# Row sums and gates in four column groups, and the key heads' stages moved forward in a hybrid encoder block on eight cores

## Chip, cores and metric
The kernel runs on one Trainium2 chip (trn2) as one program on 8 cores; core c computes the output of tokens 128c to 128c+127 and all that these need. The metric is the device time in microseconds of the slowest core, the median of some executions.

## What is computed
One layer over x (1024 tokens, width 1024), all in float32:

```
h = rmsnorm(x) * g_mix;  proj = h @ w_in
  -> A: q|k|v (8 heads of 64)   B: q|k|v (4 heads of 128)   z   beta,decay (4+4)   gates (2 x 1024)
A: each chunk of 64 attends itself and the 8 chunks before, with a bias by distance
B: q,k,v = silu(causal depthwise conv of width 4); q,k L2-normed
   beta = sigmoid(.);  g = -exp(a_log) * softplus(decay + dt_bias);  gc = cumsum(g)
   (I + tril(beta * k k^T * exp(gc_i - gc_j)))^-1 per chunk, then a scan of the state over chunks
   o = rmsnorm(o) * silu(z)
x += (sigmoid(ga) * (yA @ Wa) + sigmoid(gb) * (yB @ Wb)) @ w_out
x += swiglu(rmsnorm(x)) ;  x += sigmoid(rmsnorm(x) @ Wg) * (p @ Wp) ;  out = rmsnorm(x)
```

The change touches the row sums of x^2 (for the first rmsnorm), the 8 columns of beta and decay ("small gates"), and the order of mixer B's work on the keys.

## The kernel before
Every core gets the tokens up to its own, right-aligned in a window of 1024. Each large product is made of three passes of rounded operands: a float32 operand is split in a high part (ACT, a copy that rounds, `make_hi`, L577) and a low part (VectorE, the difference, `make_lo`, L581); hi*hi, hi*lo and lo*hi are summed in PSUM. The weights come as 136 blocks of 512 KB on SyncE's queue (L669) into `raw` buffers.

**The head.** x comes transposed, as 8 tiles x_sb[:, k] of 128 features x 1024 tokens. ACT writes the high parts (L741, L742) and squares most of the tiles (L735), VectorE the low parts (L1013, L1016) and the other squares (L1019). TensorE multiplies tile k with the first weight block: three jobs, the first conv feature for tokens 0-383, 384-703 and 704-1023 (`piece`, L1372, L1399). The row sums are products of all-ones weights with squares (`add_sums`, L1388), ahead of which VectorE adds the squares up in pairs (L1024), so that four pairs of 512-column products are left. Then the small gates are multiplied: 16 times three products with the rounded weights `wg`, padded to 128 columns (`gates`, L1379 to L1381). ACT makes rstd of the sums, 512 columns at a time (L751, L753).

**The steps.** From here on each engine follows the same list of steps (`stages`, `STAGES`, `PIECES`), written by hand. In a step, an engine first does its part of the stages put there, in their order, and then: TensorE multiplies the pieces of that step (8 pieces of a job, 24 products); VectorE empties the banks of the jobs that ended in this step (`empty`), with the convolution's four taps after the last third of a feature (`taps`, L1038, L1041), and makes the low part of a weight block when one is due; ACT makes the high parts. Steps 0 to 20 multiply jobs 3 to 23 (features 5, 6, 7 of the keys, then four of the values; three jobs a feature, of 384, 320 and 320 tokens), steps 21 to 28 attention's values in 10 half-blocks each two steps, step 29 and on the rest. There are four banks for the conv jobs. A wait at the head of a step holds back everything behind it on that engine.

The stages of steps 0 to 28, by name:
- rows, cols, decay, rates, cum, ends, gc: the small gates, scaled by rstd (L1108), turned to token rows (L1444, L1446), put through softplus (VectorE L1111 to L1121, ACT L789 to L793), made g (L1124 to L1130), summed up over tokens (TensorE L1450, L1451) and turned (L1454). ACT stores gc and POOL adds it by DMA to the masks in `aT_all` (L684).
- silu n: ACT's silu of conv feature n (L761; it needs another table than the logarithms and exponentials, L714).
- tok h: TensorE turns key head h to token rows in `one2` (L1465), once its silu is made and head h-1's kdec is done; ACT squares and sums it and makes its norm (L814 to L819). kdec h: VectorE scales it (L1139 to L1144).
- kk h: the Gram products of head h in `pair_b` (L1475); for h > 0 they wait for `aT_made` of head h-1, because they overwrite that bank. prep h: ACT's eight exponentials of decays (L828; they wait for kdec h), then VectorE multiplies by the Gram products (L1150, L1151), which makes `aT_made`. diag h: POOL copies the diagonal blocks by DMA (L689).
- inv, solve, back: VectorE turns the 32x32 diagonal blocks (L1156), inverts them row by row in 30 steps of two instructions (L1167, L1170; dealt out over SOLVES stages) and turns the result into `Tc` and `TTc` (L1174, L1175).
Step 29 begins with n32, TensorE's products with Tc (L1487), and step 30 with u32 (L1497, L1499): products of 32x32 matrices, three for each of 8 matrices in a round, whose operands and results stand on different groups of 32 partitions.

Before, the silus stand at steps 6, 6, 11, 11, 17, 17, 19, 22; tok at 7, 9, 12, 14, with kdec and kk one step later, prep two and diag three; inv at 18; solves at 19 to 27; back at 28.

## Time and profile before

| | us |
|---|---|
| median of 3 runs | 501.22 (501.01 to 501.42) |
| the profiled execution | 500.45 |
| its span on the slowest core (5) | 498.3 (others 491.8 to 496.4) |
| TensorE, VectorE, ACT busy | 442.7, 344.5, 262.0 |
| rstd on 512 columns: Ln, Exp | 0.69, 0.63 |
| one silu of 128x1024 | 1.05 |
| the cols products, L1444 and L1446 | 52.70 to 54.96 |
| VectorE's decay stage, L1111 to L1121 | 61.79 to 63.50 |
| DMA, issue to landing: weights, gc rows, one diagonal copy | 9.7, 16.1, 2.3 |

The page gives busy times of each engine, the chain that ended last, and what each engine waited for. Windows of the span give the clock granted to TensorE (1.00 is 2.4 GHz, 0.50 is 1.2 GHz).

### The profile page before, as it was taken

The numbers are of one execution on the slowest core, as the hardware profiler recorded it, in microseconds if no ns is written. First come the engines' busy times: TensorE is split into PE (matmuls) and PEld (weight loads), VectorE is DVE, ScalarE is ACT, GpSimd is POOL, SyncE is SP. The second block draws the span as 40 slices with busy tenths as digits, with TensorE's granted clock in tenths as the row PEclk, the third lists the DMA queues.
The fourth block names the chain that finished last, engine by engine and source line by source line (L and its number), as shares of the span: only waits on it lengthen the run. The fifth ranks groups of instructions, "written<-read, shape, count | busy, mean of one in ns | idle before, by whom it ended". The sixth has DMA issues, their size and how long they took to land.

```text
span 498.3 us, 7309 instructions; the slowest of 8 cores (491.8 to 498.3 us)
## 1 busy us (share of the span) xinstructions
PE 442.7 (89%) x2764; PEld 380.4 (76%) x2764; DVE 344.5 (69%) x529; ACT 262.0 (53%) x457; POOL 21.7 (4%) x47
## 2 busy tenths in 40 slices
PE   0899989899998859998979999998889899999783
PEld 0768989899996649997979777787666688887572
DVE  2785256766788874255565777658798899878883
ACT  3932016575511144432121679666478787767676
POOL 0000001032100014100000000000000000000000
PEclk9979899999999987999799999999999999999987
DMA  7861017321110221242725299957999999999931
GB/s 200 290 203 51 1 43 154 102 64 54 28 33 37 85 69 61 85 133 81 199 68 157 72 289 330 322 172 213 325 307 279 315 311 337 331 317 328 326 124 42
DMA packets 24226, 86.41 MB, mean 173 GB/s; under 512 B 2784, under 2 KB 3072, under 8 KB 23808
## 3 DMA queue, kind: packets, MB, share of 16 engines
q1 hardware_dynamic: 21312, 76.37, 47.6%
q10 hardware_dynamic: 2096, 6.96, 4.8%
q0 software_dynamic: 784, 2.62, 2.7%
q8 instruction: 22, 0.36, 0.3%
q14 instruction: 12, 0.10, 0.1%
HBM read 84.88 MB, written 0.54 MB: 171 GB/s over the span
## 4 chain that ended last, share of the span: by engine, by line
PE 59%; DVE 18%; DMA 11%; ACT 5%; DVEq 4%; issue 3%; ACTq 0%; SPq 0%
PE acc L1372 13%; DMA raw<-blocks 9%; PE acc L1575 9%; PE pair_a L1372 6%; PE acc L1358 5%; PE one L1418 4%; DVE w L581 3%; DVE kvb L1041 3%; PE acc L1366 2%; DMA x_sb<-x_t 2%; PE pair_a L1434 2%; DVE Y L1170 2%; DVE solved L1167 2%; PE pair_b L1388 2%; PE one L1615 2%
## 5 line engine op out<-in xcount | busy, mean ns | idle before, releaser
L577 ACT ACTIVATE w<-raw 128x1024 fp32r<-128x1024 f32 x66 | 68.2, 1055 | 52.1 <-DMA raw<-blocks 45.1
L581 DVE TENSOR_TENSOR w<-raw,w 128x1024 fp32r<-128x1024 f32 x66 | 79.1, 1218 | 12.3 <-ACT w L577 9.2
L1372 PE MATMUL acc<-h_new,w 128*128 128x320 f32 x376 | 69.1, 338 | 6.2 <-DVE w L581 6.2
L581 DVE TENSOR_TENSOR wl<-raw,wl 128x1024 fp32r<-128x1024 f32 x54 | 64.1, 1220 | 6.7 <-ACT wl L577 6.6
L1372 PEld LDWEIGHTS acc<-h_new,w 128*128 128x128 f32 x376 | 63.0, 210 | 6.8 <-DVE w L581 6.6
L577 ACT ACTIVATE wl<-raw 128x1024 fp32r<-128x1024 f32 x54 | 54.7, 1056 | 8.7 <-DMA raw<-blocks 8.1
L1575 PE MATMUL acc<-wl,hT 128*128 128x512 f32 x204 | 50.4, 396 | 0.6 <-DVE wl L581 0.5
L1575 PEld LDWEIGHTS acc<-wl,hT 128*128 128x128 f32 x204 | 38.0, 190 | 10.4 <-DVE wl L581 1.4
L1041 DVE SCALAR_TENSOR_TENSOR kvb<-convin,params,kvb 128x1024 f32<-128x1024 f32 x24 | 30.8, 1284 | 1.8
L1372 PE MATMUL pair_a<-h_new,w 128*128 128x320 f32 x184 | 30.4, 315 | 0.0
L1372 PEld LDWEIGHTS pair_a<-h_new,w 128*128 128x128 f32 x184 | 28.3, 192 | 0.0
L1358 PE MATMUL acc<-w,h_new 128*128 128x512 f32 x96 | 24.9, 401 | 3.8 <-DVE w L581 3.8
L1575 PE MATMUL acc<-w,hT 128*128 128x512 f32 x108 | 26.4, 393 | 0.5 <-DVE w L581 0.5
L1575 PEld LDWEIGHTS acc<-w,hT 128*128 128x128 f32 x108 | 20.2, 188 | 5.3 <-DVE w L581 0.9
L1358 PEld LDWEIGHTS acc<-w,h_new 128*128 128x128 f32 x96 | 17.4, 188 | 8.8 <-DVE w L581 5.3
L1060 DVE TENSOR_TENSOR convin<-acc,rstd 128x320 f32<-128x320 f32 (+1 forms) x12 | 6.1, 511 | 24.9 <-PE acc L1372 17.3
L1372 PE MATMUL acc<-h_old,w 128*128 128x384 f32 x88 | 18.8, 357 | 2.8 <-DVE h_new L1016 2.8
L1064 DVE TENSOR_TENSOR ka<-acc,rstd 128x320 f32<-128x320 f32 x8 | 3.9, 491 | 24.5 <-PE acc L1372 24.5
L714 ACT ACT_TABLE_LOAD x13 | 16.7, 1283 | 7.3 <-PE pair_b L1557 3.9
L1575 PE MATMUL pair_b<-wl,hidT 128*128 128x512 f32 x78 | 20.1, 403 | 0.0
L1358 PE MATMUL acc<-h_new 128*128 128x512 f32 x72 | 19.0, 403 | 1.1 <-DVE h_new L581 1.1
L581 DVE TENSOR_TENSOR h_new<-raw,h_new 128x1024 fp32r<-128x1024 f32 x16 | 19.1, 1217 | 0.0
(260 smaller groups left out, 807.0 us busy)
## 6 DMA issues: line engine op xcount, KB each, us to landing
raw<-blocks SPq DMA_DIRECT2D x136, 512.0 KB, 9.7
x_sb<-x_t SPq DMA_DIRECT2D x8, 512.0 KB, 12.7
bias<-bias ACTq DMA_DIRECT2D x4, 640.0 KB, 7.8
aT_all<-masks ACTq DMA_DIRECT2D x1, 2048.0 KB, 11.2
aT_all<-gc_rows POOLq DMA_DIRECT2D x1, 2048.0 KB, 16.1
gains<-gains ACTq DMA_DIRECT2D x1, 1536.0 KB, 13.5
Lc<-aT_all POOLq DMA_DIRECT2D x16, 32.0 KB, 2.3
x_res<-x_own ACTq DMA_DIRECT2D x1, 512.0 KB, 6.6
```

Of the source, the lines that this page charges most:

```text
L577: nc.scalar.activation(w_part(n, 0), raw_block(n), ACT.Copy).then_inc(hi_made, 1)
L581: nc.vector.tensor_tensor(w_part(n, 1), raw_block(n), w_part(n, 0).bitcast(f32), ALU.subtract).then_inc(lo_made, 1)
L714: nc.scalar.preload_act_table_set(name)
L1041: last = STT(dst, moved(buf, s), tap(f, CONV - 1 - s), dst, ALU.mult, ALU.add)
L1167: TTs(step_of, X[:, k + 1:, k:k + 1].to_broadcast([P, rest, k]), Y[:, k:k + 1, 0:k].to_broadcast([P, rest, k]), ALU.mult)
L1170: TTs(Y[:, k + 1:, 0:k], Y[:, k + 1:, 0:k], step_of, ALU.subtract)
L1358: last = mm(bank_of(j), h_new[:, a, k, window(job.tokens)], w_columns(n, b, part), start=(first and a + b == 0), stop=(end and a == 1))
L1366: last = mm(both, w[0], h_new[:, :, k, window(job.tokens)], start=first, stop=end)
L1372: last = mm(bank_of(j)[:, :job.width], w_part(n, a)[:, part * P:(part + 1) * P], h, start=(first and a + b == 0), stop=(end and a == 1))
L1388: last = mm(pair_b[:, half_of(half)], first_ones[:, :], sq[k][:, half_of(half)], start=(k == 0), stop=(k == KT - 1))
L1418: last = mm(out[:, h, :], left(h), right(h), start=True, stop=True)
L1575: last = mm(out, x[a][:, k, :], w_columns(n, b, part), start=(begins and i == 0 and a + b == 0), stop=(ends and i == len(pieces) - 1 and a ...
```

## The change
- Row sums: no additions on VectorE. For each k, four products of 256 columns with 32 columns of ones, each onto its own quarter of the partitions of `pair_b`. VectorE squares tiles 1, 3 and 5, ACT the others.
- Small gates: in float32 from x_sb itself, with `wg` = weights times gain on 32 columns, four products per k onto the quarters of `one[0]`. Both are made within the loop over k.
- rstd is made on [128, 256] (`rs`), spread to all partitions by four products (`widen`, in step 0 after two pieces), and copied by ACT. The rows are scaled with `rs` before that. cols takes four products and reads `rs`.
- Seven products with ones ahead of the head, into a bank that isn't in use yet. POOL sets `spread_row` for them and for widen.
- The second weight block is loaded ahead of x tile 6 and not of tile 1. `gc_t` has another place.
- The taps of the first feature are made in the decay stage, after its own instructions. kdec gets a drain.
- The small gates' stages, silus, tok, kk, prep, diag and inv get other steps, and kk is no longer tied to tok. The solve is dealt out over 11 stages (17 to 27). back stays at 28, and so does all from there on.

```diff
-SOLVES = 9
+SOLVES = 11
 SOLVE_STEPS = [range(1 + 30 * n // SOLVES, 1 + 30 * (n + 1) // SOLVES) for n in range(SOLVES)]
-TOK_STEPS = (7, 9, 12, 14)
-INVERSE0 = 18
-LEVELS0 = INVERSE0 + SOLVES + 2
+SILU_STEPS = (3, 4, 7, 10, 13, 16, 19, 22)
+TOK_STEPS = (4, 6, 8, 11)
+KK_STEPS = (9, 10, 12, 13)
+INVERSE0 = 16
+LEVELS0 = 29
 RECURSION0 = LEVELS0 + 3
     def put(step, name, n=0):
         at.setdefault(step, []).append((name, n))
-    put(0, "rows")
     put(1, "cols")
-    put(2, "decay")
-    put(3, "rates")
-    put(4, "cum")
-    put(5, "ends")
-    put(5, "gc")
-    for n, step in enumerate((6, 6, 11, 11, 17, 17, 19, 22)):
+    put(1, "decay")
+    put(2, "rates")
+    put(2, "cum")
+    put(3, "ends")
+    put(3, "gc")
+    for n, step in enumerate(SILU_STEPS):
         put(step, "silu", n)
     for h, step in enumerate(TOK_STEPS):
         put(step, "tok", h)
         put(step + 1, "kdec", h)
-        put(step + 1, "kk", h)
-        put(step + 2, "prep", h)
-        put(step + 3, "diag", h)
+    for h, step in enumerate(KK_STEPS):
+        put(step, "kk", h)
+        put(step + 1, "prep", h)
+        put(step + 2, "diag", h)
     put(INVERSE0, "inv")
     for n in range(SOLVES):
         put(INVERSE0 + 1 + n, "solve", n)
...
         x_sb = at("x_sb", [P, KT, S], f32, 64 * K)
         sq = [at(f"sq{k}", [P, S], f32, (96 + 4 * k) * K) for k in range(KT)]
-        SQUARES_BY_DVE = (3, 5)
-        SQUARE_SUMS = {3: (0, 1, 2), 4: (2, 3, 3), 5: (0, 2, 3), 6: (4, 5, 4)}
-        bd_rows = at("bd_rows", [16, S], f32, 144 * K)
-        wg = at("wg", [P, KT, P], f32r, 148 * K)
-        first_ones = at("first_ones", [P, P], f32, 152 * K)
-        gc_t = at("gc_t", [MATS, P], f32, 153 * K)
+        SQUARES_BY_DVE = (1, 3, 5)
+        QUARTER = S // 4
+        bd_rows = at("bd_rows", [P, QUARTER], f32, 144 * K)
+        rs = at("rs", [P, QUARTER], f32, 145 * K)
+        wg = at("wg", [P, KT, SUB], f32, 148 * K)
+        first_ones = at("first_ones", [P, SUB], f32, 149 * K)
+        spread_row = at("spread_row", [P, 4, P], f32, 150 * K)
+        gc_t = at("gc_t", [MATS, P], f32, 203 * K)
         rstd = at("rstd", [P, S], f32, 160 * K)
...
         def _(sp):
             sp.dma_start(params[:, :], params_d).then_inc(params_loaded, 16)
             for k in range(KT):
-                if k < EARLY_RAW:
-                    sp.dma_start(raw[k][:, :], blocks[k]).then_inc(raw_loaded[k], 16)
+                if k in (0, KT - 2):
+                    n = 0 if k == 0 else 1
+                    sp.dma_start(raw[n][:, :], blocks[n]).then_inc(raw_loaded[n], 16)
                 sp.dma_start(x_sb[:, k, :], x_t[k]).then_inc(x_loaded[k], 16)
             sp.dma_start(consts[:, :], consts_d).then_inc(consts_loaded, 16)
             for n in RAW_ORDER:
...
         @block.gpsimd
         def _(pool):
             g = nc.gpsimd
+            g.memset(spread_row[:, :, :], 0.0)
+            pool.drain()
+            for q in range(4):
+                last = g.memset(spread_row[SUB * q:SUB * q + 1, q, :], 1.0)
+            last.then_inc(row_made, 1)
             for step in range(ATTENTION0):
                 for name, n in STAGES[step]:
...
             act.dma_start(aT_all[:, :, :].rearrange("p (a m) i -> p a (m i)", m=MASKS),
                           masks_d.unsqueeze(1).to_broadcast([P, MATS // MASKS, MASKS * P])).then_inc(masks_loaded, 16)
             act.wait_ge(sum_ready, 1)
+            A(rs[:, :], pair_b[:, 0:QUARTER], ACT.Ln, bias=eps_col, scale=1.0 / D)
+            act.drain()
+            A(rs[:, :], rs[:, :], ACT.Exp, scale=-0.5).then_inc(rs_made, 1)
             for c in range(2):
-                A(rstd[:, half_of(c)], pair_b[:, half_of(c)], ACT.Ln, bias=eps_col, scale=1.0 / D)
-                act.drain()
-                A(rstd[:, half_of(c)], rstd[:, half_of(c)], ACT.Exp, scale=-0.5).then_inc(rstd_made, 1)
+                act.wait_ge(wide_ready, c + 1)
+                A(rstd[:, half_of(c)], pair_b[:, half_of(c)], ACT.Copy).then_inc(rstd_made, 1)
             def silu(n):
...
             TTs, STT, TS = V.tensor_tensor, V.scalar_tensor_tensor, V.tensor_scalar
             ahead = Ahead(lambda n: make_lo(dve, n))
-            V.memset(wg[:, :, :].bitcast(f32), 0.0).then_inc(wg_zeroed, 1)
-            V.memset(first_ones[:, :], 1.0)
+            V.memset(wg[:, :, :], 0.0)
+            V.memset(first_ones[:, :], 1.0).then_inc(ones_made, 1)
             dve.wait_ge(params_loaded, 16)
-            dve.wait_ge(wg_hi, 1)
-            TTs(wg[:, :, 8:16], params[:, P_G8:].rearrange("p (k c) -> p k c", c=8), wg[:, :, 0:8].bitcast(f32), ALU.subtract
-                ).then_inc(wg_made, 1)
+            dve.drain()
+            TTs(wg[:, :, 0:8], params[:, P_G8:].rearrange("p (k c) -> p k c", c=8),
+                params[:, P_GMIX:P_GMIX + KT].unsqueeze(2).to_broadcast([P, KT, 8]), ALU.mult).then_inc(wg_made, 1)
             ahead.to(0)
             for k in range(KT):
                 STT(h_new[:, 1, k, :], x_sb[:, k, OLD:S], gain, h_new[:, 0, k, :].bitcast(f32), ALU.mult, ALU.subtract
                     ).then_inc(h_lo_made, 1)
                 if k in SQUARES_BY_DVE:
-                    TTs(sq[k][:, :], x_sb[:, k, :], x_sb[:, k, :], ALU.mult)
-                if k in SQUARE_SUMS:
-                    a, b, by_act = SQUARE_SUMS[k]
-                    dve.drain()
-                    dve.wait_ge(sq_act, by_act)
-                    TTs(sq[a][:, :], sq[a][:, :], sq[b][:, :], ALU.add).then_inc(sq_added, 1)
+                    TTs(sq[k][:, :], x_sb[:, k, :], x_sb[:, k, :], ALU.mult).then_inc(sq_dve, 1)
             ahead.to(EARLY_W - 1)
             def tap(f, w):
...
                     TTs(buf[:, PAD + job.tokens[0]:PAD + job.tokens[1]], src, norm, ALU.mult).then_inc(emptied_dve, 1)
-                    if job.tokens[1] == S:
+                    if job.tokens[1] == S and j >= FIRST_JOBS:
                         taps(buf, f).then_inc(conv_made, 1)
                 elif job.kind == "key":
...
                         TTs(dst, dst, norm, ALU.mult)
                         taps_of_query(qb[:, f, :], dst, FEATS + f).then_inc(conv_made, 1)
+            dve.wait_ge(rs_made, 1)
+            dve.wait_ge(g8_ready, 1)
+            TTs(bd_rows[:, :], one[0][:, 0:QUARTER], rs[:, :], ALU.mult).then_inc(rows_made, 1)
+            for buf in convin:
+                V.memset(buf[:, 0:PAD], 0.0)
             for j in range(FIRST_JOBS):
                 if j < 2:
                     dve.wait_ge(rstd_made, j + 1)
-                if j == 0:
-                    for buf in convin:
-                        V.memset(buf[:, 0:PAD], 0.0)
                 empty(j)
             def biased(h):
...
                 for name, n in STAGES[step]:
-                    if name == "rows":
-                        dve.wait_ge(g8_ready, 1)
-                        TTs(bd_rows[:, :], one2[0:16, :], rstd[0:16, :], ALU.mult).then_inc(rows_made, 1)
                     if name == "decay":
                         dve.wait_ge(cols_ready, 1)
-                        V.tensor_copy(gates8[:, :], one[0][:, 0:64])
-                        V.tensor_copy(rstd_cols[:, :], one[0][:, 64:104])
-                        TS(half_own[:, :], one[0][:, 96:104], 0.5, None, ALU.mult).then_inc(cols_read, 1)
+                        V.tensor_copy(gates8[:, :], cols_ps[:, 0:8 * TILES])
+                        V.tensor_copy(rstd_cols[:, :], cols_ps[:, 8 * TILES:9 * TILES])
+                        TS(half_own[:, 0:1], cols_ps[:, 9 * TILES - 1:9 * TILES], 0.5, None, ALU.mult).then_inc(cols_read, 1)
                         dve.drain()
                         bias4 = params[:, P_DTB:P_DTB + 4].unsqueeze(1).to_broadcast([P, TILES, 4])
                         TTs(raw_d, raw_d, bias4, ALU.add)
                         TS(b4, raw_d, -1.0, None, ALU.mult)
                         dve.drain()
                         TTs(raw_d, raw_d, b4, ALU.max).then_inc(decay_in, 1)
+                        taps(convin[JOBS[0].feature % 2], JOBS[0].feature).then_inc(conv_made, 1)
                     if name == "rates":
                         dve.wait_ge(decay_ln, 1)
                         TS(beta[:, :], sp_a[:, :], 1.0, None, ALU.add)
                     if name == "kdec":
                         dve.wait_ge(gc_done, 1)
                         dve.wait_ge(r_made, n + 1)
...
                                   start=(first and a + b == 0), stop=(end and a == 1))
                 marked(last, j, i)
-            def gates(k, a):
-                first, end = k + a == 0, k == KT - 1 and a == 1
-                mm(one2[:, 0:OLD], wg[:, k, :], h_old[a][:, k, :], start=first, stop=False)
-                mm(one2[:, OLD:BANK], wg[:, k, :], h_new[:, a, k, 0:BANK - OLD], start=False, stop=end)
-                return mm(one2[:, BANK:S], wg[:, k, :], h_new[:, a, k, BANK - OLD:], start=first, stop=end)
-            def add_sums(k, added, by_act):
-                pe.wait_ge(sq_added, added)
-                pe.wait_ge(sq_act, by_act)
-                for half in range(2):
-                    last = mm(pair_b[:, half_of(half)], first_ones[:, :], sq[k][:, half_of(half)], start=(k == 0), stop=(k == KT - 1))
+            def gates(k):
+                for q in range(4):
+                    last = mm(one[0][quarter(q), 0:QUARTER], wg[:, k, :], x_sb[:, k, q * QUARTER:(q + 1) * QUARTER],
+                              start=(k == 0), stop=(k == KT - 1))
+                return last
+            def add_sums(k):
+                by_dve = sum(1 for n in SQUARES_BY_DVE if n <= k)
+                if k in SQUARES_BY_DVE:
+                    pe.wait_ge(sq_dve, by_dve)
+                else:
+                    pe.wait_ge(sq_act, k + 1 - by_dve)
+                for q in range(4):
+                    last = mm(pair_b[quarter(q), 0:QUARTER], first_ones[:, :], sq[k][:, q * QUARTER:(q + 1) * QUARTER],
+                              start=(k == 0), stop=(k == KT - 1))
                 if k == KT - 1:
                     last.then_inc(sum_ready, 1)
+            def widen():
+                pe.wait_ge(rs_made, 1)
+                for q in range(4):
+                    last = mm(pair_b[:, q * QUARTER:(q + 1) * QUARTER], spread_row[:, q, :], rs[:, :], start=True, stop=True)
+                    if q % 2:
+                        last.then_inc(wide_ready, 1)
+            pe.wait_ge(ones_made, 1)
+            pe.wait_ge(row_made, 1)
+            for n in range(7):
+                mm(banks[3][0:SUB, 0:QUARTER], first_ones[:, :], spread_row[:, 0:2, :], start=True, stop=True)
             for k in range(KT):
                 for j in range(FIRST_JOBS):
                 pe.wait_ge(h_lo_made, 2 * k + 2)
                 for j in range(FIRST_JOBS):
                     piece(j, k, FIRST_LO)
-                if k == 5:
-                    add_sums(0, 3, 0)
-                if k == 6:
-                    add_sums(4, 4, 0)
-            add_sums(6, 4, 5)
-            add_sums(7, 4, 6)
-            pe.wait_ge(wg_made, 1)
-            for k in range(KT):
-                for a in range(2):
-                    last = gates(k, a)
+                if k == 0:
+                    pe.wait_ge(wg_made, 1)
+                last = gates(k)
+                if k:
+                    add_sums(k - 1)
+            add_sums(KT - 1)
             last.then_inc(g8_ready, 1)
             def heads(out, left, right, ready):
                         pe.wait_ge(consts_loaded, 16)
                         pe.wait_ge(rows_made, 1)
-                        for t in range(TILES):
-                            mm(one[0][:, t * 8:(t + 1) * 8], bd_rows[:, tile_of(t)], fold, start=True, stop=True)
-                        for t in range(WINDOW // P):
-                            last = tr(one[0][:, 64 + 8 * t:72 + 8 * t], rstd[0:8, OLD + t * P:OLD + (t + 1) * P], ident[0:8, 0:8])
+                        by_tile = cols_ps[:, 0:8 * TILES].rearrange("p (q u c) -> p u q c", u=2, c=8)
+                        of_rs = cols_ps[:, 8 * TILES:9 * TILES].rearrange("p (q u) -> p u q", u=2)
+                        for u in range(2):
+                            mm(by_tile[:, u], bd_rows[:, tile_of(u)], fold.rearrange("p (q c) -> p q c", c=8), start=True, stop=True)
+                            last = mm(of_rs[:, u], rs[:, tile_of(u)], own_row, start=True, stop=True)
                         last.then_inc(cols_ready, 1)
                     if name == "cum":
                         pe.wait_ge(g_made, 1)
...
                     if name == "score":
                         scores(0)
                 for j, i in PIECES[step]:
+                    if step == 0 and i == 2:
+                        widen()
                     piece(j, i)
             def stream(name, x, out, start=0, end=None, begins=True, ends=True):
...
```

## Rows read from the trace of the kernel before

**Rows 1.** The page, chain that ended last: share of the span by engine.
```profile
PE 59%; DVE 18%; DMA 11%; ACT 5%; DVEq 4%; issue 3%; ACTq 0%; SPq 0%
```
**Rows 2.** Windows: from:to, length, busy (instructions) of each engine, PEclk, DMA share, GB/s.
```profile
340.00:480.00 140.00, 128.52 (x566) 100.46 (x566) 121.11 (x131) 98.94 (x122) 0.00 (x0) 0.99 0.97 312
```
**Rows 3.** Timeline, TensorE in the head: start, us, line, tile, shapes, count.
```profile
11.67 0.66 PE L1399 MATMUL acc<-h_old,w 128*128 128x384 f32 x1 [11.67 <-ACT h_old L741]
...
34.92 0.74 PE L1399 MATMUL acc<-h_old,w 128*128 128x384 f32 x1
...
36.72 3.60 PE L1388 MATMUL pair_b<-sq,first_ones 128*128 128x512 f32 x8
...
39.76 0.74 PE L1379 MATMUL one<-h_old,wg 128*128 128x384 f32 x1
...
48.42 4.35 PE L1372 MATMUL pair_a<-h_old,w 128*128 128x384 f32 x24
```
**Rows 4.** Waits: engine, tile, line, whom it waited for: us in total, times, longest.
```profile
PE acc L1358 <- DVE w L581: 3.1, 2, 2.4
PE one L1450 <- DVE g_log L1130: 2.0, 1, 2.0
PE pair_b L1475 <- DVE aT_all L1151: 1.6, 1, 1.6
PE pair_a L1487 <- DVE TTc L1175: 5.6, 1, 5.6
```
**Rows 5.** Timeline, u32 products of a round, the first and the last.
```profile
188.40 0.26 PE L1497 MATMUL pair_a<-TTc,Ns 32*32 32x32 f32 x1
...
189.23 0.24 PE L1497 MATMUL pair_a<-TTc,Ns 32*32 32x32 f32 x1
```
**Rows 6.** Windows, TensorE's clock (PEclk, third from the end) after waits.
```profile
55.90:59.00 3.10, 3.10 (x14) 3.10 (x13) 0.00 (x0) 0.00 (x0) 0.00 (x0) 0.50 0.02 5
160.60:163.00 2.40, 0.04 (x1) 0.00 (x0) 2.24 (x4) 0.00 (x0) 0.00 (x0) 1.00 0.00 0
...
182.00:192.00 10.00, 8.36 (x106) 8.01 (x107) 5.66 (x10) 3.99 (x7) 5.26 (x14) 0.50 0.17 54
```
**Rows 7.** Groups by line, VectorE, 11 to 33 us: count | busy us, mean ns | idle before.
```profile
L1016 DVE SCALAR_TENSOR_TENSOR h_new<-x_sb,params,h_new 128x640 fp32r<-128x640 f32 x8 | 7.0, 881 | 0.4
L1013 DVE SCALAR_TENSOR_TENSOR h_old<-x_sb,params,h_old 128x384 fp32r<-128x384 f32 x8 | 4.9, 615 | 3.4 <-ACT h_old L741 3.4
L1024 DVE TENSOR_TENSOR sq<-sq,sq 128x1024 f32<-128x1024 f32 x4 | 4.9, 1225 | 0.3
```
**Rows 8.** The chain in order of time, TensorE: start, us.
```profile
81.96 0.87 PE one L1465 x8
82.83 3.53 PE pair_a L1372 x24
86.36 1.78 PE pair_b L1475 x16
```
**Rows 9.** Timeline, ACT: silus, exponentials, squares of a head, its last instruction.
```profile
100.01 2.01 ACT L761 ACTIVATE kvb<-kvb 128x1024 f32<-128x1024 f32 x2
...
103.33 2.16 ACT L828 ACTIVATE aT_all<-aT_all,c_e 128x128 f32<-128x128 f32 x7
...
108.38 0.28 ACT L814 ACTIVATE squared<-one 128x128 f32<-128x128 f32 x1 [2.60 <-PE one L1465]
...
111.13 0.20 ACT L819 ACTIVATE rinv<-ln_ss 128x8 f32<-128x8 f32 x1
```
**Rows 10.** Timeline, VectorE: emptying and taps of a feature, prep 3, TTc.
```profile
122.33 0.49 DVE L1060 TENSOR_TENSOR convin<-acc,rstd 128x320 f32<-128x320 f32 x1 [1.58 <-PE acc L1372]
...
123.75 4.00 DVE L1041 SCALAR_TENSOR_TENSOR kvb<-convin,params,kvb 128x1024 f32<-128x1024 f32 x3
...
133.06 0.28 DVE L1151 TENSOR_TENSOR aT_all<-pair_b,dec 128x128 f32<-128x128 f32 x1
...
181.71 1.87 DVE L1175 STREAM_TRANSPOSE TTc<-Y 128x1024 f32<-128x1024 f32 x1
```

More of the change, by code:

```diff
@@ L38 @@
 MASKS = 4
-N_CONST = C_FOLD + 8
+C_OWN = C_FOLD + 32
+N_CONST = C_OWN + 8
 P_GMIX, P_CONV = 0, KT
@@ L468, in hybrid_block @@
         nmax, row_sum, r_sum = tiny("nmax", 2), tiny("row_sum", 4), tiny("r_sum", 2)
-        rstd_cols, half_own = tiny("rstd_cols", 40), tiny("half_own", 8)
+        rstd_cols, half_own = tiny("rstd_cols", TILES), tiny("half_own", 8)
         ssx, ss_eps, ln_x, rstd_x = tiny("ssx", 8), tiny("ss_eps", 4), tiny("ln_x", 4), tiny("rstd_x", 4)
-        rstd_own = rstd_cols[:, 32:33]
+        rstd_own = rstd_cols[:, TILES - 1:TILES]
         assert off[0] <= 171 * K
@@ L501, in hybrid_block @@
         onorm = consts[:, C_ONORM:C_ONORM + P]
-        fold = consts[0:16, C_FOLD:C_FOLD + 8]
+        fold = consts[:, C_FOLD:C_FOLD + 32]
+        own_row = consts[:, C_OWN:C_OWN + 4]
         eps_col = params[:, P_EPS:P_EPS + 1]
@@ L518, in blocks_of @@
             return bank.rearrange("p (m i) -> p m i", i=n)
+        cols_ps = one[1]
         tok_ps, kk_ps = by_head(one2[:, :]), by_head(pair_b[:, :])
@@ L544, in hybrid_block @@
             "hi_made lo_made multiplied emptied_dve emptied_act")
-        h_hi_made, h_lo_made, sq_act, sq_added, sum_ready, rstd_made, rows_made, cols_ready, cols_read = sems(
-            "h_hi_made h_lo_made sq_act sq_added sum_ready rstd_made rows_made cols_ready cols_read")
-        wg_zeroed, wg_hi, wg_made, g8_ready = sems("wg_zeroed wg_hi wg_made g8_ready")
+        h_hi_made, h_lo_made, sq_act, sq_dve, sum_ready, rs_made, wide_ready, rstd_made, rows_made, cols_ready, cols_read = sems(
+            "h_hi_made h_lo_made sq_act sq_dve sum_ready rs_made wide_ready rstd_made rows_made cols_ready cols_read")
+        wg_made, g8_ready, ones_made, row_made = sems("wg_made g8_ready ones_made row_made")
         rate_made, decay_in, decay_ln, g_made, gc_ready, gc_read, gct_ready, gct_made, gc_done, gdiff_made = sems(
@@ L730, in _ @@
             A(rate[:, :], params[:, P_ALOG:P_ALOG + B_HEADS], ACT.Exp).then_inc(rate_made, 1)
-            act.wait_ge(wg_zeroed, 1)
-            A(wg[:, :, 0:8], params[:, P_G8:].rearrange("p (k c) -> p k c", c=8), ACT.Copy).then_inc(wg_hi, 1)
             def square(k):
@@ L767, in gate @@
                 if job.kind == "tile":
-                    A(va_tok[:, c, :], bank_of(j), ACT.Copy, scale=rstd_cols[:, 8 * c:8 * c + 1]).then_inc(emptied_act, 1)
+                    A(va_tok[:, c, :], bank_of(j), ACT.Copy, scale=rstd_cols[:, TILES - 5 + c:TILES - 4 + c]).then_inc(emptied_act, 1)
                 elif job.kind == "z":
@@ L1138, in _ @@
                         dve.wait_ge(r_made, n + 1)
+                        dve.drain()
                         TTs(of_head(c_a, n), of_head(beta, n), of_head(rk2, n), ALU.mult)
@@ L1691, in constants @@
     c[:, C_CUM:C_CUM + P] = j <= i
-    c[:, C_FOLD:] = (j < 16) & (j % 8 == i[:, :8])
+    c[:, C_FOLD:C_OWN] = (j % 32 < 8) & (j // 32 == i[:, :32] // 8) & (j % 8 == i[:, :32] % 8)
+    c[:, C_OWN:C_OWN + 4] = j == 32 * i[:, :4]
     return c
```

## The prediction
> **What bounds the kernel now.** I read the page's chain first: TensorE holds 59% of it, VectorE 18%, DMA 11% [rows 1]. Then the stretches: from 340 to 480 us the DMA engines are 97% busy, so that part is bound by weight traffic [rows 2]. Its transfers are released by work done from about 200 to 300 us, and the change alters nothing from step 29 on (first instruction: the Tc products, line 1487, at 183.64 us). So whatever moves that instruction moves the end by about as much. The question is the time at which the Tc products begin.
>
> Two points divide the time ahead of it. Step 0 begins when the gates' products are through, at 48.42 us [rows 3]. From there to 183.64 are 135.2 us, of which TensorE waits in four places, all for VectorE: 2.0, 1.6, 3.1 (two waits) and 5.6 us, 12.3 in all [rows 4]. So 122.9 us are TensorE's own work there.
>
> **The head (0 to step 0).** Today TensorE starts at 11.7 us and multiplies block by block as x arrives; it then still has four pairs of float32 products for the row sums and 48 for the gates. The last two pairs are eight records in 3.60 us with the modelled end of the last one in it, 430 to 450 ns each; 512 columns twice at 2.4 GHz are 427 ns, so a product is two records and four passes. The gates run from 39.76 to 48.42, 8.7 us [rows 3].
> After the change each k adds 4+4 products of 256 columns. Per k that is 8 x 256 columns x 4 passes = 8192 passes: 3.4 us if one follows another (as many as the last two pairs), 0.86 us if four column groups run side by side. The nearest rows are the u32 products: 48 records in 0.88 us (188.40 to 189.23 and one more) at a granted clock of 0.50, which is 1.2 GHz [rows 5, 6]. Two passes of 32 columns would be 53 ns a record, 2.6 us in a row. They ran three at a time, two of the three on the same rows and on different column groups, float32 too. I take 0.86 us.
> The weights' part of a k took 1.80 us at the high clock (34.92 to 36.72, the gap of 0.24 after float32 products in it) [rows 3]. I add 0.24 for the second change of kind. So 2.9 us per k, 8 k: 23.2 us from 11.7, or 34.9. The first products ran at the low clock until 18 us, which would cost 3.2 us; the seven warm-up products may save all or none of it; I take half: step 0 starts at 36.5. Bounds: 31 (ACT and VectorE set the pace: from 11.56, 8 x 1.5 for the low halves and 3 x 1.22 for squares is 27.2 [rows 7], then the last k's products, 3 to 4 us) and 57 (nothing overlaps: 1.80+0.24+3.4 per k, 55.2, and 1.6 for the clock). ACT, with as many elements, keeps about the same pace. Dropping the additions (4 x 1.23) frees VectorE, and that wait is what the head loses. The second weight block behind x costs nothing, needed only in step 0. Gain 11.9 us (17 to -9).
> The Trainium skill, "TensorEngine Tiling (Array Packing)", Key Properties, says that a change of tiling mode drains TensorE. The gaps of 0.24 and 0.52 us around float32 products here are all that I have of such a switch, so it is within the figure taken; were the switch free, the sum would be 1.9 us less.
>
> **Steps 0 to 28, from step 0 = 0.** Here I follow the longest chain, with these durations [rows 3, 8 to 10]: a 384-column job 4.27, a 320-column job 3.53, turning a head (tok) 0.87, Gram products (kk) 1.8; VectorE: emptying 0.5, taps 4.85 (5.4 from the start of the emptying to the end of the third accumulation), rounding a block 1.14, prep 1.35; ACT: table 1.3, silu 1.05, squares and logs of a head 2.85, eight exponentials 2.46.
> - Two pieces, then widen: rs is made at about 1.0 (Ln and Exp on 256 columns, against 0.69 + 0.63 for 512), four products of 256 columns 1.7; step 0 ends at 6.1. Cols shrink from 2.2 us to 0.85: 6.95.
> - Decay 1.75, and behind it on VectorE now the taps of the first job (4.85), the emptying of job 4 (0.5), a block (1.14), and only then the rates (0.7): g is made at 15.85. TensorE is at cum already at 10.5. **Wait 5.3** (2.0 today [rows 4]). The taps were hidden by the gates' 8.7 us before; that cover is gone.
> - Cum 0.47, job 5 3.53, empty and taps 5.35, gdiff and kds 0.45, table, silu: 28.0. Tok 0 in step 4 needs that silu and is reached at 24.25. **Wait 3.75** (none today, silus stand a step earlier).
> - Tok, jobs 7 and 8 (36.0); tok, 9, 10; tok, 11 (49.1); empty and taps (54.5); on ACT table, silu 3, table, exponentials (60.6); prep 0 on VectorE (61.95). Kk 1 stands in the same step as prep 0, writes the same bank and waits for it; TensorE arrives at 49.1+1.8+4.27 = 55.2. **Wait 6.8** (1.6 today, where a step lies between them).
> - Kk, job 13, tok 3 (68.2); ACT's squares and exponentials (73.5); prep 1 (74.95); kk 2 is reached at 71.75. **Wait 3.2**.
> - Taps (80.2), table, silu 4, table, exponentials (86.3), prep 2 (87.7); kk 3, again in one step with its prep, is reached at 81.05. **Wait 6.6**.
> - Kk, job 16 (93.05), empty, a block, prep 3: 96.0. Today prep 3 ends at 133.3, 84.9 us after step 0. Two steps earlier in the list, it comes 11 us later.
> - From there VectorE is the bound, as today: from 133.34 to the end of TTc at 183.44 are 50.1 us [rows 10], with two features' taps. Now three are left and two more emptyings: 50.1 + 4.85 + 1.0 - 0.3 = 55.7, so TTc ends at 151.7. TensorE has 52.6 us of work there and waits 0.9 and 3.1.
> The waits come to 29.8 us instead of 12.3, so 151.7 us instead of 135.2: **16.5 us lost**. The check by work: 151.7 - 29.8 = 121.9, today 122.9; widen adds 1.7, cols take away 1.4, and jobs 4 and 5 lose 1.6 us today to a fallen clock that I leave out.
> The DMAs: gc's transfer lands some 16 us after its issue, at about 39, well ahead of prep 0 at 58; today ACT waited 5.4 us for it. The diagonal copies of head 3 (2.3 issue, 2.3 landing) are in at 100.7, before VectorE has ended its taps. SP's queue has nothing new but the moved block. POOL's memsets go beside the first loads. The added drain in kdec is about 0.1 us four times, in rounding.
>
> **The clock.** After today's wait of 5.6 us the granted clock was 0.50 from 182 to 192 us, with TensorE busy 8.4 of it: 4.2 us lost. After the wait of 2.4 at 160.6 it stayed at 1.00; a fall after the tiny cols products held 3.1 us, 1.6 lost [rows 6]. Three new waits are about as long as the 5.6 one and each stands before products on the chain. Bounds 0 and 3 x 4.2; I take 2 each. The wait before Tc shrinks to 3.1, which gives back 0 to 4.2; I take 2. Net 4 lost.
>
> **Sum.** The profiled execution took 500.45 us (span 498.3 and 2.15 around it): 500.45 - 11.9 + 16.5 + 4 = 509.0. The median, 501.22, stands 0.8 above it, within what two executions differ by. Forecast 509, on its own 503 to 516.
>
> **Rivals.**
> - *No gain from column groups.* In a row: head 57 instead of 36.5, 529 us. For it: K is 128 here, and the overlapping rows had 32. Against: [rows 5]. Chance 0.10.
> - *Neighbours only.* Each product leaves two records on one group; if these must follow each other, and order holds, only the second record of one and the first of the next overlap: 9 x 0.213 = 1.9 us per k, 8.4 us more, 517. Against: the u32 products would then have taken 1.3 us, and took 0.88. Chance 0.08. The Trainium skill, "TensorE: Matmul & The Clock Gate", Part 3, The mechanism, has such a rule: matmuls start and end strictly in program order.
> - *Faster: the head at VectorE's pace, no clock lost.* Warm-up holds, switches are free, step 0 starts at 31; the clock stays at 1.00 through the three waits and the Tc products begin warm: 500.45 - 17.4 + 16.5 - 4.2 = 495.4. For it: 2.4 us of idle did not drop the clock. Against: 5.6 did. It turns where head gain and clock together exceed 16.5. Chance 0.14.
> - *The change does what it says.* The waits that I foresee don't arise and the old 8.7 us for VectorE go: 500.45 - 11.9 - 8.7 = 480. Against: kk 1 and kk 3 in the step of the prep they wait for. Chance 0.06.
> - Forecast: 0.62.
>
> The range reaches from the third rival to the second, 495 to 523. A measurement of this kernel tells about 0.2% from no change. Faster: both faster rivals, 0.19. Same: 0.04, out of the forecast's lower edge. Slower: 0.77.
>
> **What would show it.** Head: step 0's first job at 36 us; the eight records of four products within about 0.43 us; at 57, nothing overlapped. Waits of TensorE at cum (5), tok 0 (4), kk 1 and kk 3 (7 each), kk 2 (3), for VectorE or ACT; a clock of 0.5 behind the long ones; Tc products near 192 us. If kk 1 and 3 don't wait, or VectorE's tail from prep 3 is much under 55 us, the forecast is wrong. A shift at the Tc products that isn't found at the end would refute the first part.

## The result and the profile after

The changed kernel takes 511.97 us (median of 4, 510.74 to 516.83) against 501.32 (501.01 to 502.2): a ratio of 1.0236, 95% interval 1.0199 to 1.0273. It is slower, by about 10.7 us; whether by more than 2%, the interval leaves just open. The forecast was 509.0, range 495 to 523. The profiled execution took 513.13 us, its slowest core (0) 511.3. Some executions fall in a slower state, in which the cores of one die show a lower granted clock; the medians and ranges below include them, while the ratios and their intervals leave out those told apart as slow.

The page of the changed kernel, the chain by engine. TensorE holds less of it than in [rows 1], VectorE and ACT more:

```profile
PE 52%; DVE 21%; DMA 11%; ACT 7%; issue 4%; DVEq 3%; POOL 0%; ACTq 0%; SPq 0%
```

Its timeline, TensorE, where [rows 3] stood: start, us, line, tile, shapes, count.

```profile
12.98 0.66 PE L1424 MATMUL acc<-h_old,w 128*128 128x384 f32 x1 [5.47 <-ACT h_old L751]
...
31.70 0.64 PE L1387 MATMUL one<-x_sb,wg 128*32 128x256 f32 x8
32.15 0.61 PE L1399 MATMUL pair_b<-sq,first_ones 128*32 128x256 f32 x8
32.70 0.44 PE L1424 MATMUL acc<-h_old,w 128*128 128x384 f32 x1
...
35.73 1.31 PE L1380 MATMUL pair_a<-h_old,w 128*128 128x384 f32 x6
36.88 1.99 PE L1408 MATMUL pair_b<-rs,spread_row 128*128 128x256 f32 x8
...
198.27 1.06 PE L1509 MATMUL pair_a<-Tc,aT_all 32*32 32x32 f32 x32 [3.66 <-DVE TTc L1183]
```

The head did what it was to do: step 0 begins at 35.73 instead of 48.42. The four gates' products of one k, eight records, start at 31.70, the four for the sums at 32.15. But the Tc products start at 198.27 instead of 183.64. On the way TensorE waits in these places, to be set beside [rows 4] (waits, from step 0 on: us in total, times, longest):

```profile
PE pair_b L1497 <- DVE aT_all L1159: 15.1, 3, 6.9
PE one L1472 <- DVE g_log L1137: 4.8, 1, 4.8
PE one L1487 <- ACT kvb L773: 3.9, 1, 3.9
PE pair_a L1509 <- DVE TTc L1183: 3.7, 1, 3.7
PE acc L1366 <- DVE w L588: 1.6, 1, 1.6
```

These are kk 1 to 3, cum, tok 0, Tc and a weight block, 29.3 us with one of 0.2. Windows of the same core (PEclk third from the end) behind the waits at cum, tok 0, kk 1, kk 3 and Tc, as in [rows 6]; in 5 us, 46 to 51, TensorE is busy for 0.41:

```profile
46.00:51.00 5.00, 0.41 (x3) 0.14 (x1) 4.77 (x8) 0.00 (x0) 0.00 (x0) 0.96 0.00 2
51.00:58.00 7.00, 6.74 (x28) 6.75 (x29) 0.20 (x2) 0.47 (x4) 0.00 (x0) 0.54 0.26 75
...
68.00:73.00 5.00, 5.00 (x27) 5.00 (x26) 0.27 (x1) 4.48 (x21) 0.00 (x0) 0.69 1.05 220
104.00:110.00 6.00, 6.00 (x30) 6.00 (x30) 0.00 (x0) 0.00 (x0) 1.15 (x3) 0.61 0.13 22
...
131.00:140.00 9.00, 8.57 (x48) 8.57 (x49) 1.21 (x4) 1.39 (x5) 2.31 (x4) 0.72 0.09 15
...
196.00:206.00 10.00, 7.73 (x103) 7.37 (x104) 5.66 (x11) 3.60 (x7) 5.26 (x14) 0.57 0.18 54
```

Behind each of these waits stands a stretch at low clock (0.54 to 0.72 as the mean of a window), and the products in it are those that VectorE or ACT wait for next.

The cores start their x at slightly different times, so I compare medians over the eight cores, read from each core's timeline, for all kernels of this study:

```
                        step 0   Tc starts   step 0 to Tc   Tc to end   span
before                   46.8      182.0        135.2         312.7     495.0
changed                  32.8      194.8        162.3         313.0     507.4
e1  head alone           32.7      164.1        131.4         312.3     477.4
e2  steps alone          46.7      205.4        159.1         309.1     515.0
e3  kk apart             32.5      186.6        153.8         309.8     497.1
e4  clock kept           32.0      185.6        154.1         311.5     497.3
e5  taps behind rates    31.9      189.0        157.8         311.4     499.9
e6  no warm-up           32.7      194.7        161.0         311.3     506.0
e7  one step forward     32.1      163.7        131.7         312.4     476.2
e8  head alone, fill     32.8      164.3        131.5         307.8     471.7
e9  one step, fill       32.0      164.2        131.8         307.0     471.2
e10 head, fill, again    32.0      163.5        131.6         306.8     470.5
```

So the head gives 14.0 us, the steps take 27.1, and from Tc on nothing changes: what the first part of the prediction assumed, that the end moves with the Tc products, holds here. It is not exact: in e2 and e3 the part behind Tc is some 3 us shorter (309.1 and 309.8), and why is not shown.

### The profile page after: what moved, and what is told of

Same layout as the page of the kernel before. It is cut to its first block, busy times and chain, and to the rows that moved or that the text cites. A ratio compares the mean times of both kernels' runs of the same rounds, so it can differ in the third digit from the quotient of the medians.

```text
span 511.3 us, 7458 instructions; the slowest of 8 cores (504.0 to 511.3 us)
## 1 busy us (share of the span) xinstructions
PE 444.5 (87%) x2837; PEld 379.7 (74%) x2837; DVE 339.1 (66%) x526; ACT 265.8 (52%) x459; POOL 22.4 (4%) x52
## 4 chain that ended last, share of the span: by engine, by line
PE 52%; DVE 21%; DMA 11%; ACT 7%; issue 4%; DVEq 3%; POOL 0%; ACTq 0%; SPq 0%
PE acc L1380 11%; DMA raw<-blocks 9%; PE acc L1599 8%; PE acc L1366 5%; DVE kvb L1048 5%; PE one L1439 4%; DVE w L588 4%; PE pair_a L1380 4%; PE acc L1374 2%; DMA x_sb<-x_t 2%; PE pair_a L1455 2%; DVE Y L1178 2%; DVE solved L1175 2%; DVE wl L588 2%; PE one L1639 2%
## 5 line engine op out<-in xcount | busy, mean ns | idle before, releaser
L588 DVE TENSOR_TENSOR w<-raw,w 128x1024 fp32r<-128x1024 f32 x66 | 79.1, 1219 | 15.8 <-ACT w L584 12.7
L1380 PEld LDWEIGHTS pair_a<-h_new,w 128*128 128x128 f32 x184 | 29.3, 199 | 0.0
L1497 PE MATMUL pair_b<-kvb 128*128 128x128 f32 x64 | 13.0, 386 | 15.1 <-DVE aT_all L1159 15.1
L1497 PEld LDWEIGHTS pair_b<-kvb 128*128 128x128 f32 x64 | 12.1, 289 | 16.0 <-DVE aT_all L1159 16.0
## 6 DMA issues: line engine op xcount, KB each, us to landing
x_sb<-x_t SPq DMA_DIRECT2D x8, 512.0 KB, 12.7
```

What stands on the lines that cost most here:

```text
L588: nc.vector.tensor_tensor(w_part(n, 1), raw_block(n), w_part(n, 0).bitcast(f32), ALU.subtract).then_inc(lo_made, 1)
L1380: last = mm(bank_of(j)[:, :job.width], w_part(n, a)[:, part * P:(part + 1) * P], h, start=(first and a + b == 0), stop=(end and a == 1))
L1497: last = mm(kk_ps[:, t, :], k_t, k_t, start=True, stop=True)
```

## The experiments

**Which half loses?** e1 keeps the changed head and has the steps of before, with kk tied to tok again and the old silu steps; only decay and rates stay one step earlier (1 and 2), with the first feature's taps in the decay stage:

```diff
-SOLVES = 11
+SOLVES = 9
...
-SILU_STEPS = (3, 4, 7, 10, 13, 16, 19, 22)
-TOK_STEPS = (4, 6, 8, 11)
-KK_STEPS = (9, 10, 12, 13)
-INVERSE0 = 16
-LEVELS0 = 29
+TOK_STEPS = (7, 9, 12, 14)
+INVERSE0 = 18
+LEVELS0 = INVERSE0 + SOLVES + 2
...
-    put(2, "cum")
-    put(3, "ends")
-    put(3, "gc")
+    put(4, "cum")
+    put(5, "ends")
+    put(5, "gc")
```

> The changed kernel's head with the steps of the kernel before (decay and rates one step earlier, so that the first feature's taps precede the second's; cum at step 4 as before). Theory W (the loss is in waits that the new step list makes): TensorE waits from step 0 to the Tc products as in the kernel before (kk 1 about 1.6 us, blocks 3.1, Tc 5.6, cum at most 2), step 0 starts at 35 to 36 us, Tc products near 169 to 171, 487 to 490 us in all. Rival V (VectorE has to do the same work after an earlier start, so the head's gain is eaten by the wait for Tc whatever the step list): Tc wait above 10 us and 497 to 501 us.

Measured: 483.08 us, ratio 0.9622 (0.9572 to 0.9673). The head alone is 3.8% faster than the kernel before. Its waits from step 0 on:

```profile
PE pair_a L1506 <- DVE TTc L1180: 4.7, 1, 4.7
PE acc L1363 <- DVE w L585: 2.3, 1, 2.3
PE pair_b L1494 <- DVE aT_all L1156: 1.6, 1, 1.6
```

Rival V falls: an earlier start isn't eaten by VectorE. The kernel is some 4 us faster than expected: the head gave 14.1 us on the median core, and step 0 to Tc took 131.4 instead of 135.2. There is no wait at cum any more (2.0 before), the wait for Tc is 0.9 shorter and that for blocks 0.8. The head was changed as a whole here; what its parts are worth singly was tried only for the warm-up products (e6).

e2 is the other half, the kernel before with the changed step list:

```diff
-TOK_STEPS = (7, 9, 12, 14)
-INVERSE0 = 18
...
+SILU_STEPS = (3, 4, 7, 10, 13, 16, 19, 22)
+TOK_STEPS = (4, 6, 8, 11)
+KK_STEPS = (9, 10, 12, 13)
+INVERSE0 = 16
...
-    put(2, "decay")
-    put(3, "rates")
-    put(4, "cum")
...
+    put(1, "decay")
+    put(2, "rates")
+    put(2, "cum")
```

> The kernel before with the changed kernel's step list alone (kdec with its drain, gc_t at its new place; the first feature's taps stay in the head). Theory W: waits at tok 0, kk 1, kk 2 and kk 3 as in the changed kernel (about 4, 7, 3, 5), about 2.5 at cum, and falls of the clock behind the long ones: 520 to 526 us. Rival H (the new waits come of the new head, which leaves VectorE behind): no wait above 3 us and 498 to 503 us.

Measured: 529.54 us in four runs (521.88, 522.35, 536.72, 544.57), ratio 1.0409 (1.034 to 1.0479). The waits that matter here:

```profile
PE pair_b L1479 <- DVE aT_all L1155: 16.8, 3, 7.0
PE one L1469 <- ACT kvb L764: 4.0, 1, 4.0
PE one L1454 <- DVE g_log L1133: 2.4, 1, 2.4
```

The same waits stand in it without the new head; they come of the step list, and rival H falls. The wait at cum is 2.4, as without the first taps in front. From step 0 to Tc the halves don't simply add: the head alone gives -3.8 us there, the steps alone +23.9, both together +27.1, 7.0 more than the sum. Most of that is at cum: with the taps of the first feature in front of g, the early cum waits 4.8 us (e5).

**Is it the distance between prep and kk?** e3 changes one line of the changed kernel:

```diff
-KK_STEPS = (9, 10, 12, 13)
+KK_STEPS = (7, 9, 11, 13)
```

> The changed kernel with the Gram products at steps 7, 9, 11, 13 instead of 9, 10, 12, 13, each with its prep one step and its diagonal copies two steps later: no prep stands any more in the step of the kk that waits for it. Theory W, by the same chain as in the prediction: waits of 4.4 at kk 1, 2.3 at kk 2, 4.1 at kk 3 (10.8 instead of 15.1), prep 3 about 6 us earlier: 502 to 507 us. Rival C (the falls of the clock are most of it and come with any wait of some us): 510 to 512. Rival V (VectorE's work bounds the stretch): no change, 511 to 512.

Measured: 503.01 us, ratio 1.0015 (0.9983 to 1.0046). The longest waits but that for Tc, which stays at 3.7:

```profile
PE pair_b L1497 <- DVE aT_all L1159: 8.9, 2, 4.4
PE one L1472 <- DVE g_log L1137: 4.8, 1, 4.8
PE one L1487 <- ACT kvb L773: 4.0, 1, 4.0
```

6.2 us less of waiting at kk made Tc 8.2 to 8.5 us earlier; most of the rest is the clock's, as the table under e4 shows. One line brings the kernel back to the time of the kernel before, as theory W said. It is still 20 us behind e1: the other waits, at cum and tok 0 and 8.9 us at kk, are all there.

**What does the clock cost?** e4 leaves all waits for other engines and fills them; the function is called ahead of each stage in TensorE's loop over the steps:

```diff
+            FILL = {("cum", 0): 16, ("tok", 0): 12, ("kk", 1): 26, ("kk", 2): 10, ("kk", 3): 18, ("n32", 0): 10}
+
+            def fill(name, n, step):
+                count = FILL.get((name, n), 0)
+                if count:
+                    j = PIECES[step][0][0]
+                    emptied(pe, ON_BANK_BEFORE[j])
+                    for _ in range(count):
+                        mm(bank_of(j)[:, 0:P], ident, ident, start=True, stop=True)
```

> The changed kernel with idle time filled: ahead of cum, tok 0, kk 1, kk 2, kk 3 and the Tc products, TensorE makes 16, 12, 26, 10, 18 and 10 extra products of the identity (128 columns, float32) into the next job's bank, about 0.21 us each, a little less than the wait there. Their results are overwritten. The waits for other engines are the same. Theory C (falls of the clock behind the waits cost about 11 us before the Tc products and 4 behind them): granted clock near 1.00 throughout, Tc products 8 to 12 us earlier, 497 to 503 us. Theory W alone (only the waits count; slow products are absorbed by later waits): 509 to 514 us.

Measured: 501.79 us, ratio 1.0021 (0.9981 to 1.006). Its timeline at kk 1 shows the filling (26 products, two records each) and what is left of the wait. The windows show the clock behind cum, around tok 0, behind kk 1 with kk 2, and around kk 3, where 2.7 us of waiting are left:

```profile
89.06 5.97 PE L1467 MATMUL acc<-consts 128*128 128x128 f32 x52
96.16 2.05 PE L1509 MATMUL pair_b<-kvb 128*128 128x128 f32 x16 [1.13 <-DVE aT_all L1159]
```

```profile
48.00:58.00 10.00, 8.76 (x57) 8.72 (x58) 5.27 (x10) 0.73 (x5) 1.37 (x1) 1.00 0.16 56
58.00:70.00 12.00, 10.64 (x79) 10.18 (x77) 5.07 (x12) 8.56 (x25) 0.00 (x0) 1.00 0.96 197
...
100.00:120.00 20.00, 18.60 (x140) 18.21 (x139) 10.16 (x14) 11.34 (x37) 2.37 (x4) 1.00 0.12 34
120.00:140.00 20.00, 17.80 (x109) 17.80 (x110) 10.89 (x13) 5.87 (x14) 4.76 (x8) 0.91 0.16 40
```

From step 0 to Tc it takes 154.1 instead of 162.3 us, though TensorE does more. So the falls of the clock cost 8.2 us there at least, and theory W alone falls (it said 509 to 514 in all). The same can be read without an experiment. Cut the stretch from step 0 to Tc in windows of 1 us: what TensorE was idle, and its busy time multiplied by what the granted clock lacked of 1.00, which is an estimate of the time lost to the clock. Medians of the eight cores, in us:

```
                        idle    lost to the clock
before                  12.3     1.7
changed                 29.6    11.2
e1  head alone           8.8     1.7
e2  steps alone         27.2    10.8
e3  kk apart            23.2     9.5
e4  clock kept          10.6     0.8   (filling counts as busy)
e5  taps behind rates   27.6     9.3
```

So of the 27.1 us that the steps take, 17.3 are waiting, 9.5 are the clock, and 0.3 is left. The Trainium skill, "TensorE: Matmul & The Clock Gate", HAM oscillation, describes the same in a loop that waits for a DMA between its groups of products: the idle stretch puts the clock down, and the next group starts slowly. This trace agrees, with 0.54 behind the wait at cum and 1.00 once it was filled.

**The first feature's taps.** e5 moves them behind g:

```diff
                         TTs(raw_d, raw_d, b4, ALU.max).then_inc(decay_in, 1)
-                        taps(convin[JOBS[0].feature % 2], JOBS[0].feature).then_inc(conv_made, 1)
...
                         STT(g4, g4, -1.0, per_head, ALU.mult, ALU.mult).then_inc(g_made, 1)
+                        taps(convin[JOBS[0].feature % 2], JOBS[0].feature).then_inc(conv_made, 1)
+                        dve.drain()
```

> The changed kernel with the first feature's taps moved from the decay stage (step 1) to the end of the rates stage (step 2), behind g. Theory W: g is made about 3 us earlier, the wait at cum falls from 4.8 to about 2, that at tok 0 stays near 4, the Tc products come 2 to 3 us earlier, and with the clock no longer falling behind cum another 3: 506 to 510 us. Rival V (VectorE's work sets the end, in whatever order): 511 to 513.

Measured: 509.92 us, ratio 1.0179 (1.0126 to 1.0233). The wait at cum is 2.4 instead of 4.8, that at tok 0 stays at 3.9, and the waits at kk grow from 15.1 to 16.7. Step 0 to Tc shrinks by 4.5 us: 2.0 less idle and 1.9 less lost to the clock, by the table above. The intervals of this kernel and the changed one overlap in total time, so the stretch is the better evidence. One thing expected came only in part: the clock was to stay up behind the shorter wait. It did on three cores; on the other five, the profiled one among them, where the wait ends at 46.44, it fell:

```profile
50.00:53.00 3.00, 3.00 (x13) 3.00 (x12) 1.28 (x1) 0.00 (x0) 0.00 (x0) 0.50 0.00 0
```

**The warm-up products.** e6:

```diff
-            for n in range(7):
-                mm(banks[3][0:SUB, 0:QUARTER], first_ones[:, :], spread_row[:, 0:2, :], start=True, stop=True)
```

> The changed kernel without the seven products with ones ahead of the head. If they raise the clock for the head, it now rises some 2 us later and step 0 begins 1 to 2 us later, at 37 to 38 us: 512 to 514 us. If they do nothing (the clock rises only behind the first dense products), step 0 begins at 35.7 as with them and the time is the same, 511 to 512.

Measured: 514.75 us in three runs (509.64 to 515.37), ratio 1.0229 (1.0087 to 1.0371): in total time not to be told from the changed kernel. The timelines tell more. The first product on x, core 4, with the warm-up and without:

```profile
8.56 0.41 PE L1424 MATMUL acc<-h_old,w 128*128 128x384 f32 x1 [1.24 <-ACT h_old L751]
...
8.38 0.66 PE L1422 MATMUL acc<-h_old,w 128*128 128x384 f32 x1 [8.38 <-ACT h_old L751]
```

With the warm-up it takes 0.41 us on seven of the eight cores, without it 0.66 on all eight. So the seven products do raise the clock for the first product. The exception is core 0, the profiled one, whose x came 5.47 us after the warm-up's end: 0.66, at a granted clock of 0.50. What is left of it at step 0 is small. On two cores, 4 and 7, the clock stayed at 1.00; on the other five it fell to 0.50 within 2 us and stayed there for 3 to 7. From the first product on x to step 0 the eight cores take 23.1 to 24.4 us without the warm-up, mean 23.7, and 21.9 to 24.5 with it, mean 23.1. The nine kernels with this head have 22.9 as their mean over 72 cores. So the warm-up gives some 0.6 to 0.8 us.

**Can the stages go forward without the waits?** e7 has the changed head and the steps of before moved forward by one (silus at 5, 5, 10, 10, 16, 16, 18, 21, kk one step behind tok), with the first feature's taps behind g as in e5. Its edit against the changed kernel, in part:

```diff
-SOLVES = 11
+SOLVES = 10
...
-TOK_STEPS = (4, 6, 8, 11)
-KK_STEPS = (9, 10, 12, 13)
-INVERSE0 = 16
-LEVELS0 = 29
+TOK_STEPS = (6, 8, 11, 13)
+INVERSE0 = 17
...
-    put(2, "cum")
-    put(3, "ends")
-    put(3, "gc")
...
+    put(3, "cum")
+    put(4, "ends")
+    put(4, "gc")
```

> The changed kernel's head; the step list of the kernel before with all stages moved forward by one step (cols, decay 1, rates with the first taps behind them 2, cum 3, ends and gc 4, silus 5, 5, 10, 10, 16, 16, 18, 21, tok 6, 8, 11, 13 with kk one later, inv 17, ten solves), so that a step still lies between each prep and the kk that waits for it. Theory W: waits at cum and kk under 2 us each, the wait for Tc falls from 4.7 to 1 to 3, total 479 to 483, a few us under the head alone with the old steps (483.1). Rival V (VectorE already works without a pause behind prep 3, and ACT's waits for the gc rows take the gain): the same as that, 482 to 486.

Measured: 482.82 us, ratio 0.9638 (0.959 to 0.9687), the same as e1. Waits:

```profile
PE pair_a L1507 <- DVE TTc L1181: 4.7, 1, 4.7
PE acc L1364 <- DVE w L585: 1.8, 1, 1.8
PE pair_a L1364 <- DVE convin L1064: 1.6, 1, 1.6
PE one L1485 <- DVE kdec_all L1150: 1.5, 1, 1.5
PE one L1485 <- ACT kvb L770: 0.7, 1, 0.7
```

Prep 3 ends at 114.07 in its trace, 79.7 us after step 0, against 114.91 and 81.7 in e1: two microseconds, not a step's 3.6. The waits moved to tok and to a bank. And these two are lost again before Tc: from prep 3 to the end of TTc VectorE takes 51.9 us, against 49.6 in e1. In that stretch it now waits 0.6 us for TensorE on four cores, this one among them, and 1.3 us on all eight for the diagonal copies of head 3, which inv needs:

```profile
115.14 0.49 DVE L1064 TENSOR_TENSOR convin<-pair_a,rstd 128x320 f32<-128x320 f32 x1 [0.60 <-PE pair_a L1378]
...
118.08 2.07 DVE L1162 STREAM_TRANSPOSE X<-Lc 128x1024 f32<-128x1024 f32 x1 [1.32 <-DMA Lc<-aT_all]
```

So rival V forecast the time, but "VectorE works without a pause behind prep 3" is only a part of why. Whether a list with inv left where it was would gain was not tried.

**The wait for Tc.** e8 is e1 with 18 products ahead of Tc (`FILL = {("n32", 0): 18}`, with the function of e4).

> The changed kernel's head with the steps of the kernel before (as in the run of the head alone, 483.1 us) and 18 products of the identity, 3.8 us, ahead of the Tc products, in idle time of 4.7. Their results are overwritten. Theory C: the clock, which fell to 0.50 from about 166 to 176 us there, stays near 1.00, the end comes 3 to 4 us earlier, 479 to 480. Otherwise: 483.

Measured: 482.67 us in runs that spread from 476.42 to 487.46, without an interval. Its profiled execution is the fastest of them. The ten microseconds from the Tc products on, e1 and then e8:

```profile
164.60:174.60 10.00, 10.00 (x118) 9.31 (x119) 4.64 (x9) 4.00 (x7) 5.36 (x14) 0.52 0.19 63
...
166.50:176.50 10.00, 9.96 (x184) 9.23 (x184) 5.96 (x11) 5.34 (x10) 7.39 (x17) 1.00 0.33 106
```

Tc starts as late as in e1, but from there to the end it is 307.8 instead of 312.3 us. e10 repeats it in more rounds, e9 does the same to e7:

> The head alone with the filled wait for Tc once more, in more rounds, as the earlier run had no interval: by the medians of its cores it ended 5.7 us earlier than the head alone (471.7 against 477.4), of which 4.5 behind the Tc products. Theory C: 478 to 480, a ratio of about 0.955. If the earlier profile was a chance: 482 to 483, 0.962.

Measured: 475.67 us, ratio 0.9529 (0.9485 to 0.9574).

> The kernel moved forward by one step (482.8 us) with 18 products of the identity, 3.8 us, ahead of the Tc products (idle time there 4.7), as in the run of the head alone with such products. Their results are overwritten. Theory C: clock near 1.00 behind Tc, 3 to 5 us gained, 478 to 480. Theory V (the stretch from prep 3 to Tc is VectorE's, so moving forward adds nothing): the same as e10, within 1 us.

Measured: 475.71 us, ratio 0.9537 (0.9496 to 0.9577). Both beat the kernel before by 4.6 to 4.7%, and by the ratios the changed one by some 35 us; theory C had expected 478 to 480. That the two are equal confirms e7: the step forward, as it was made there, adds nothing.

## Why the prediction was right, and where its terms were off

- *The end moves with the Tc products.* Right for this pair: Tc to end is 312.7 and 313.0 us.
- *The column groups overlap.* Right. Eight records of 256 columns take 0.45 us (31.70 to 32.15); in a row they would take 1.7, with neighbours alone overlapping 1.07. A k takes 2.60 us, not 2.9. The two rivals on the groups are out. The Trainium skill, "TensorE: Matmul & The Clock Gate", Part 3, The mechanism, has matmuls start and end strictly in program order; whatever order they had here, it didn't keep the four products apart, as 0.45 us shows.
- *The head, 11.9 us.* Too small: 14.0 on the median core; 12.7 on the profiled ones, because x came 1.3 us later on the one after. The term that was too large is the k, by eight times 0.3 us. I had priced two changes of kind in it at 0.24 us each; with 1.60 for the weights' part (1.80 with one change in the forecast) and 1.00 for the eight products (31.70 to 32.70, where 0.86 was forecast for the products themselves), both together cost about 0.2. The slow start was about right: from the first product to step 0 the profiled core took 22.75 us, of which eight k are 20.8, so 1.95 where I took 1.6.
- *The waits.* The list in the prediction and the trace, in us: cum 5.3 and 4.8; tok 0 3.75 and 3.9; kk 1 6.8 and 6.9; kk 2 3.2 and 3.2; kk 3 6.6 and 5.0; blocks 0.9 and 1.6; Tc 3.1 and 3.7; together 29.3 measured, and 29.65 forecast (the prediction wrote 29.8). VectorE's tail from prep 3 (141.99) to the end of TTc (198.21) is 56.2 us, forecast 55.7:

```profile
141.71 0.28 DVE L1159 TENSOR_TENSOR aT_all<-pair_b,dec 128x128 f32<-128x128 f32 x1
...
196.33 1.88 DVE L1183 STREAM_TRANSPOSE TTc<-Y 128x1024 f32<-128x1024 f32 x1
```

  e2 shows that these waits are the step list's, and e3 that 6.2 us of them go when no kk stands in the step of the prep it waits for.
- *The clock, 4 us net.* Under-sized, and the term that missed most. I took 2 us for each of three waits and gave back 2 behind Tc. Before Tc, falls stood behind five waits, those of 3.9 and 3.2 among them (0.69 behind tok 0; kk 2's products took 3.48 us instead of 1.95), and cost at least 8.2 us (e4), 11.2 by the estimate from the windows, against 6. Behind Tc nothing came back: a wait of 3.7 dropped the clock (0.57) like one of 5.6. Prep 3 came 106.3 us after step 0, not 96 and 6 for the clock; with the waits filled (e4) it came 98.5 us after it.
- *The sum.* By medians of the cores -14.0 and +27.1 make +13.1, where I had -11.9, +16.5 and +4, +8.6. The two errors, 2 us too little for the head and some 6 too little for the clock (some 5 before Tc, 2 behind), partly cancel. That 509 came so near to 512 is in part luck of that kind; that it would be slower, and why, is not.
- Of the two faster rivals, that the change does what it says is excluded by the waits; the other by the clock.

The method worked for the waits because the step list is static: a stage's wait could be read off from which engine reaches it in which step. It had no such rule for the clock, and there it missed.

## What to carry to other kernels

In a hand-written step list, ask of each stage that waits for another one how many steps lie between; with the producer in the same step, the consumer's engine idles for the producer's whole chain (here table loads, a silu and eight exponentials, 7 us). Moving a chain "forward" in the list makes it later if it stalls the engine that feeds it. Price a stall with the slower clock behind it: filling an idle stretch with products whose results are thrown away was worth 5 us at the wait for Tc, which was left as it was.
